# The second experts taken in an order that the token counts set

### What is the reference?

```python
N_EXPERTS = 32
TOP_K = 4
D_EXPERT = D_MODEL      # 1024
...
    logits = (xt @ router_w + router_b).astype(jnp.float32)
    top_v, top_e = lax.top_k(logits, TOP_K)
    gate = jax.nn.softmax(top_v, axis=-1)
...
    def expert_block(args):
        rows, e = args
        xb = xt[rows]
        hb = xb @ w1[e] + b1[e]
        g, u = hb[:, :D_EXPERT], hb[:, D_EXPERT:]
        g = jnp.minimum(g, SWIGLU_LIMIT)
        u = jnp.clip(u, -SWIGLU_LIMIT, SWIGLU_LIMIT)
        glu = g * jax.nn.sigmoid(g * SWIGLU_ALPHA)
        return ((u + 1.0) * glu) @ w2[e] + b2[e]
...
    out = jnp.zeros((N, D), y.dtype).at[row_tok].add(y * row_w[:, None].astype(y.dtype))
```

### What was edited?

The first two experts keep their places. VectorE sorts the other 30 by token count (a key of 32 times the count plus the expert's number, in four rounds of the eight largest), and fills two tables on one partition: `sizes`, the class of the expert at each place, and `column_of`, its column in `rank` and `combine`. The 15 largest stand at the third, fifth, ... place in falling order, the 15 others at the fourth, sixth, ... place, also in falling order, so that the expert with the fewest tokens is the last. SyncE and VectorE read the table for each expert; TensorE reads only `sizes`, as before.

```diff
+            def expert_at(p):
+
+                return sp.value_load(column_of[0:1, bass.ds(p + 1, 1)], min_val=1, max_val=NE2) - 1
+
             def pair2(i, wait_of, first=False):
 
                 for k in range(12):
+                    if k % 6 == 0:
+                        e = k // 6 if first else expert_at(2 * i + k // 6)
                     if k % 6 == 0 and not first:
 
                         sp.wait_ge(PD, wait_of(k))
-                        sp.dma_start(b1q[0:97:32, k // 6], b1e[bass.ds(8 * i + 4 * (k // 6), 4), :])\
+                        sp.dma_start(b1q[0:97:32, k // 6], b1e[bass.ds(4 * e, 4), :])\
                             .then_inc(sem(f"b1_loaded{k // 6}"), 16)
-                    expert2((j + k) % RING, k % 6, 2 * i + k // 6, wait_of(k))
+                    expert2((j + k) % RING, k % 6, e, wait_of(k))
...
+            sp.wait_ge(sem("experts_ordered"), 1)
...
-            def picks(b, e, buf):
+            def picks(b, e, buf, after=None):
 
                 slots = iota if b == 1 else slots_of[:, bass.ds(size_of(dve, e) * P, P)]
+                at = e + 1 if b == 1 else column(dve, e + 1)
+                if after is not None:
+                    dve.wait_ge(PD, after)
                 for t in range(NT):
-                    ins = v.tensor_scalar(pick[:, buf, t], slots, rank[:, t, bass.ds(e, 1)], None, ALU.is_equal)
+                    ins = v.tensor_scalar(pick[:, buf, t], slots, rank0[:, t, bass.ds(at, 1)], None, ALU.is_equal)
...
+            def experts_ordered():
+
+                for r in range(4):
+                    c = slice(8 * r, 8 * r + 8)
+                    src = keys[r % 2]
+                    link(v.max(out=by_count[:, c], in_=src))
+                    link(v.max_index(out=expert_by_count[:, c], in_max=by_count[:, c], in_values=src))
+                    if r < 3:
+                        link(v.match_replace(out=keys[1 - r % 2], in_to_replace=by_count[:, c], in_values=src,
+                                             imm_value=-1.0))
+                link(v.tensor_tensor(out=by_count[:, 0:2], in0=by_count[:, 0:2], in1=fixed_key, op=ALU.subtract))
...
+                for table, c in ((sizes, 0), (column_of, 1)):
+                    v.tensor_copy(table[0:1, 3:32:2], class_and_column[:, c, 2:17])
+                    ins = v.tensor_copy(table[0:1, 4:33:2], class_and_column[:, c, 17:32])
+                link(ins, "experts_ordered")
+
             ranks(NE2, "rk2")
             start_experts(2)
...
             dve.sem_inc(sem("outputs_added2"), 1)
+            experts_ordered()
```

More of the change, by code:

```diff
@@ L103, in build @@
         comb = comb0[:, :, 1:33]
-        rank = sb("rank", NT * 33).rearrange("p (t e) -> p t e", t=NT)
+        rank0 = sb("rank", NT * 34).rearrange("p (t e) -> p t e", t=NT)
+        rank = rank0[:, :, 1:34]
         sizes = sb("sizes", 34, mybir.dt.int32)
@@ L432, in build @@
         sum2 = rt_s[:, 192:194]
+        I32 = mybir.dt.int32
+        column_of = lamv[0:1, 0:34].bitcast(I32)
+        keys = [lamv[0:1, 40:72], lamv[0:1, 72:104]]
+        by_count = lamv[0:1, 104:136]
+        expert_by_count = lamv[0:1, 136:168].bitcast(U32)
+        class_and_column = lamv[0:1, 168:232].rearrange("p (c e) -> p c e", c=2)
+        key_first = sub_g[0:1, 0:32]
+        fixed_key = sub_g[0:1, 32:34]
         n_vec, n_small, n_p = 11, 19, 24
@@ L451, in size_of, with column @@
             return eng.value_load(sizes[0:1, bass.ds(e + 1, 1)], min_val=0, max_val=4)
+        def column(eng, e):
+            return eng.value_load(column_of[0:1, bass.ds(e, 1)], min_val=0, max_val=NE2)
         def looped(eng, start, end):
@@ L1425, in ranks @@
                     over_96 = rank[0:1, 0, 0:n]
+                    v.scalar_tensor_tensor(out=keys[0], in0=count, scalar=32.0, in1=key_first, op0=ALU.mult, op1=ALU.add)
                     v.tensor_scalar(some, count, float(H4), -2.0, ALU.is_gt, ALU.mult)
@@ L1484, in start_experts, with add_outputs @@
                 dve.sem_inc(sem(f"ys_ready{b}"), 1)
-            def add_outputs(b, e, dst):
+            def add_outputs(b, e, dst, at):
                 dve.wait_ge(sem(f"scattered{b}"), e + 1)
@@ L1492, in add_outputs @@
                                                      in0=ps[2 + t][:, 512 * h:512 * h + 512],
-                                                     scalar=comb0[:, t, bass.ds(e, 1)],
+                                                     scalar=comb0[:, t, bass.ds(at, 1)],
                                                      in1=dst[:, t, 512 * h:512 * h + 512], op0=ALU.mult, op1=ALU.add)
@@ L1517, in _ @@
                     dve.sem_inc(sem("sg_free"), 1)
-                    add_outputs(1, e, X)
+                    add_outputs(1, e, X, e)
                     dve.wait_ge(sem("outputs_added1"), e + 1)
-            add_outputs(1, n1_exp, X)
+            add_outputs(1, n1_exp, X, n1_exp)
             dve.wait_ge(sem("outputs_added1"), n1_exp + 1)
@@ L1646, in _ @@
             routing_ahead(NE2, 1.0)
+            link(v.memset(rank0[:, :, 0:1], -1.0))
+            link(v.tensor_copy(key_first, io32[0:1]))
+            for e, key in enumerate((2.0 ** 21, 2.0 ** 20)):
+                link(v.memset(key_first[:, e:e + 1], key))
+                link(v.memset(fixed_key[:, e:e + 1], key))
+            for c in range(3):
+                link(v.memset(column_of[:, c:c + 1], c))
+            link(v.memset(column_of[:, 33:34], 0))
             link(v.memset(ACC, 0.0))
@@ L1678, in _, with more_than @@
             link(v.tensor_tensor(out=lg2, in0=lg2, in1=over(m16[:, :, 0:1], [P, NT, 32]), op=ALU.subtract), "route2_exp")
+            def experts_ordered():
[8 more added lines that the diff above has]
+                link(v.tensor_tensor(out=by_count[:, 0:2], in0=by_count[:, 0:2], in1=fixed_key, op=ALU.subtract))
+                some, over_96 = keys[0], keys[1]
+                def more_than(n):
+                    return 32.0 * n + 31.5
+                v.tensor_scalar(some, by_count, more_than(H4), -2.0, ALU.is_gt, ALU.mult)
+                link(v.tensor_scalar(over_96, by_count, more_than(S96), 2.0, ALU.is_gt, ALU.mult))
+                v.scalar_tensor_tensor(out=some, in0=by_count, scalar=more_than(H2), in1=some, op0=ALU.is_gt, op1=ALU.add)
+                link(v.scalar_tensor_tensor(out=over_96, in0=by_count, scalar=more_than(P), in1=over_96, op0=ALU.is_gt,
+                                            op1=ALU.add))
+                link(v.tensor_copy(class_and_column[:, 1], expert_by_count))
+                v.tensor_tensor(out=class_and_column[:, 0], in0=over_96, in1=some, op=ALU.subtract)
+                link(v.tensor_scalar(class_and_column[:, 1], class_and_column[:, 1], 1.0, None, ALU.add))
+                for table, c in ((sizes, 0), (column_of, 1)):
+                    v.tensor_copy(table[0:1, 3:32:2], class_and_column[:, c, 2:17])
+                    ins = v.tensor_copy(table[0:1, 4:33:2], class_and_column[:, c, 17:32])
+                link(ins, "experts_ordered")
             ranks(NE2, "rk2")
@@ L1721, in hidden2, with outputs_of_all @@
                 ins.then_inc(sem("hidden_ready2"), 1)
-            def outputs_of_all(e):
+            def outputs_of_all(e, at):
                 dve.wait_ge(PD, 6 * e + (base_pd2 + 6))
@@ L1728, in outputs_of_all @@
                         v.scalar_tensor_tensor(out=ACC[:, t, 512 * h:512 * h + 512], in0=ps[2 + t][:, 512 * h:512 * h + 512],
-                                               scalar=comb0[:, t, bass.ds(e + 1, 1)],
+                                               scalar=comb0[:, t, bass.ds(at, 1)],
                                                in1=ACC[:, t, 512 * h:512 * h + 512], op0=ALU.mult, op1=ALU.add)
@@ L1735, in _ @@
                     e = 2 * i + k
-                    dve.wait_ge(PD, 6 * e + (base_pd2 + 1))
-                    picks(2, e + 1, 1 - k)
+                    picks(2, e + 1, 1 - k, after=6 * e + (base_pd2 + 1))
                     def body(w):
@@ L1741, in body @@
                         dve.wait_ge(sem("hidden_ready2"), e + 1)
-                        add_outputs(2, e, ACC)
+                        add_outputs(2, e, ACC, column_before)
                         if w == T:
                             dve.wait_ge(sem("outputs_added2"), e + 2)
-                            outputs_of_all(e)
+                            outputs_of_all(e, own_column)
+                    column_before, own_column = column(dve, e), column(dve, e + 1)
                     by_class2(dve, size_of(dve, e), body)
@@ L1757, in last_rows @@
                 dve.wait_ge(sem("last_scattered"), t + 1)
+                at = column(dve, NE2)
                 for h in range(2):
                     c = slice(512 * h, 512 * h + 512)
-                    link(v.scalar_tensor_tensor(out=ACC[:, t, c], in0=ps[2 + t][:, c], scalar=comb0[:, t, NE2:NE2 + 1],
```

(1 more changed line is left out.)

### What did one profiled run look like?

How to read it: one execution, slowest core, us unless ns; L and a number is a source line. 1 busy time by engine, 2 the same in 40 slices (tenths; PEclk the granted TensorE clock), 3 DMA queues, 4 the chain that set the end, 5 groups by cost and what they waited for, 6 DMA issues and landing times.

```text
span 2131.8 us, 27912 instructions
## 1 busy us (share of the span) xinstructions
PE 1897.8 (89%) x10445; PEld 1010.2 (47%) x10446; DVE 573.0 (27%) x1121; ACT 386.8 (18%) x700; POOL 9.2 (0%) x25
## 2 busy tenths in 40 slices
PE   8999998999998998999877898989989778888786
PEld 6674545666655785554433334333444323333333
DVE  2374533222215024341421212121122212211213
ACT  1222202222121014431111101111111111111101
POOL 1000000000000000000000000000000000000000
PEclk9999999999999999999989899999999998999998
DMA  8764256999975363112569997798999999999980
GB/s 284 273 225 166 83 197 219 369 376 375 371 270 196 101 232 122 60 60 79 211 257 415 416 415 320 281 418 354 415 416 413 414 415 413 415 405 416 416 347 20
DMA packets 175508, 620.85 MB, mean 291 GB/s; under 512 B 12254, under 2 KB 21149, under 8 KB 142537
## 3 DMA queue, kind: packets, MB, share of 16 engines
q1 hardware_dynamic: 174896, 616.90, 74.4%
q10 hardware_dynamic: 408, 0.74, 0.1%
HBM read 616.56 MB, written 1.05 MB: 290 GB/s over the span
## 4 chain that ended last, share of the span: by engine, by line
PE 77%; DMA 14%; issue 4%; DVE 3%; ACT 2%; ACTq 0%; DVEq 0%; SPq 0%
DMA ring<-exp_w 14%; PE pairs L2213 13%; PE pairs L1817 11%; PE pairs L1808 7%; PE pairs L2134 5%; PE pairs L2313 4%; PE pairs L2342 4%; PE pairs L2370 4%; PE pairs L2333 3%; PE pairs L1870 3%; PE pairs L2062 3%; PE pairs L2163 3%; PE pairs L2299 2%; PE pairs L2216 2%; PE pairs L2358 2%
## 5 line engine op out<-in xcount | busy, mean ns | idle before, releaser
L2213 PE MATMUL pairs<-ring,r_at 128*32 128x512 f32 (+1 forms) x2176 | 354.6, 655 | 82.5 <-DMA ring<-exp_w 43.3
L2213 PEld LDWEIGHTS pairs<-ring,r_at 128*32 128x32 f32 (+1 forms) x2176 | 87.4, 123 | 239.4 <-issue 227.5
L1817 PE MATMUL pairs<-ring,x_T 128*128 128x512 f32 (+1 forms) x416 | 158.3, 537 | 2.1 <-ACT x_T L917 1.5
L2313 PE MATMUL pairs<-ring,r_big 128*32 128x512 f32 (+1 forms) x896 | 123.4, 595 | 32.4 <-issue 32.4
L1808 PE MATMUL pairs<-x_T,ring 128*128 128x256 f32 x656 | 146.6, 385 | 6.1 <-DVEq L1043 5.4
L1808 PEld LDWEIGHTS pairs<-x_T,ring 128*128 128x128 f32 x656 | 126.1, 193 | 25.2 <-DVEq L1043 6.0
L1476 DVE TENSOR_SCALAR r_big<-r_u,rank 128x128 f32 x66 | 15.9, 283 | 447.4 <-PE pairs L2181 421.9
L2342 PEld LDWEIGHTS pairs<-r_big,r_mix 128*128 128x128 f32 x1056 | 125.4, 195 | 18.6 <-issue 18.6
L2370 PE MATMUL pairs<-r_at,r_big 128*128 128x512 f32 x256 | 126.1, 638 | 8.4 <-issue 8.2
L2342 PE MATMUL pairs<-r_big,r_mix 128*128 128x128 f32 x1056 | 125.7, 278 | 2.6 <-DVE r_big L1476 2.6
L2134 PE MATMUL pairs<-ring,r_at 128*64 128x256 f32 x1024 | 113.3, 379 | 1.7 <-ACT r_at L860 1.7
(11 more groups left out here) (390 smaller groups left out, 1950.8 us busy)
## 6 DMA issues: line engine op xcount, KB each, us to landing
ring<-exp_w SPq DMA_DIRECT2D x192, 2048.0 KB, 20.4
ring<-w_in SPq DMA_DIRECT2D x23, 2048.0 KB, 9.0
ring<-w_gate SPq DMA_DIRECT2D x16, 2048.0 KB, 11.5
ring<-w_up SPq DMA_DIRECT2D x16, 2048.0 KB, 13.6
ring<-w_down SPq DMA_DIRECT2D x16, 2048.0 KB, 9.7
ring<-mod_w SPq DMA_DIRECT2D x12, 2048.0 KB, 14.7
ring<-w_out SPq DMA_DIRECT2D x4, 2048.0 KB, 7.7
ring<-w_branch SPq DMA_DIRECT2D x3, 2048.0 KB, 11.0
```

The costliest lines, as they stand in the source:

```text
L1817: ins = mm(out[:, t, 0:n], xT[:, k, P * t:P * t + P], w[:, k, c0:c0 + n], start=(k == 0), stop=(k == nk - 1 and bias is None))
L2213: mm(out, stat(k), w_[:, k % 2, 512 * q:512 * q + 512], start=(k == 0), stop=False)
L2313: ins = mm(ps[2][w * x:w * x + w, 512 * o_:512 * o_ + 512], HTF[:, at:at + w], w_[:, f, 512 * o_:512 * o_ + 512], start=(half == 0 and f % ...
```

### What were the times without the change?

| what | value |
|---|---|
| median of 3 runs (lowest to highest) | 2128.97 us (2120.64 to 2130.69) |
| span of the profiled execution | 2131.8 us |
| TensorE matmul busy over the span | 1897.8 us (89%) |
| VectorE busy, ScalarE busy | 573.0 us (27%), 386.8 us (18%) |
| bytes moved, mean rate | 620.85 MB, 291 GB/s |
| highest rate in a slice or window | 416 to 418 GB/s |
| chain of waits, whole span | TensorE 77%, DMA 14%, issue 4%, VectorE 3% |
| first matmul of the first expert's up product | 1080.9 us |
| GB/s in the 40 us windows from 1200 to 1480 us | 414, 417, 289, 393, 261, 416, 351 |
| GB/s in the windows from 1480 to 2040 us | 399, then 401 to 417 |
| GB/s in 2040 to 2080 and 2080 to 2132 us | 309, 21 |
| first clamp of the up product (L1706), pieces by rows and columns | 64x512 x25, 128x512 x9, 128x1024 x1 |

### Faster or slower?

New time over old: 1.0053, so slower.

| | time, median (lowest to highest) | ratio to the kernel before, 95% interval |
|---|---|---|
| before, runs beside the changed kernel | 2129.09 us (2120.64 to 2132.88), 6 runs | |
| changed kernel | 2140.78 us (2135.95 to 2149.68), 6 runs | 1.0053 [1.0031, 1.0076] |
| changed kernel, taken again in a second group | 2141.92 us (2131.83 to 2153.69), 7 runs | 1.0078 [1.0049, 1.0108] |

The change makes the kernel slower by 0.5 to 0.8%: 12 to 13 us by the medians, 11 to 17 us by the ratios. The page of the profiled execution of the changed kernel: busy times, the transfer rate in 40 slices, and the chain of waits by engine.

The account below looks back on a forecast made before the run. Weight loads were taken to bound the second experts, TensorE only on large ones. A tail 35 us shorter and 28 us more DMA idle, with a free sort, gave -7 us, so 2122 us; range 2106 to 2138.

Parts of the forecast that it names:

- two large terms: Second experts: 35 us less tail after the last load, against 28 us given back by more DMA idle; sum -7 us.
- What bounds the stage: Second experts: weight loads set the pace, 30.3 us per expert at 416 GB/s; TensorE takes longer only on large experts.
- The tail: After the last load: a 32-row expert last leaves about 8 us instead of 43 with the 128-row one, 35 us less.
- The crowd costs 28 us: Third to ninth expert: large ones alternate with 32-row ones, so DMA idles about 60 us instead of 32.
- The forecast's own terms: Third to ninth expert: TensorE needs about 289 us, loads 212, the ring absorbs some 14; idle put at about 60 us.
- The sort and the look-ups cost nothing: Beside the first expert's matmuls: the sort's some 25 small VectorE operations cost nothing; look-ups got no term.
- The strongest way to the other side: Each crowded pair loses 4 us more by code loading and lower clock: idle 76 us, about 2138 us; slower given 0.13.

### Why was the prediction wrong?

The forecast was 2122 us, 7 us less than before, as the sum of two large terms: a shorter tail (-35) and more idle time of the transfers (+28). The time came out at 2140.8 us, 11.7 more. The main cause: the order crowds the one 128-row and the three 96-row experts into the third to ninth place, with only one 32-row expert between two of them. The weights come at up to 416 GB/s into a ring that holds one expert, and while TensorE works on a large expert the ring fills and the transfers stop (inside the 128-row expert there are 3 us at 0 GB/s with TensorE busy throughout). In those seven experts 72.8 us of transfer time were lost; the old order lost 35.6 us around its three 96-row experts. That gives back more than the small last expert saves. With the same sort and the same last expert, but the four large ones seven places apart, the kernel took 2110.9 us, 30 less than the changed kernel and 25 less than with the same sort and the old order. A smaller part of the miss, some 5 us, is what the sort and the look-ups cost, which the forecast put at nothing.

Point by point:

- *What bounds the stage* (loads of 30.3 us for each expert, TensorE only on large experts): right. The transfers ran at 287 to 293 GB/s during the 96-row experts of the crowd, and at 412 to 413 well behind it.
- *The tail, from the landing of the last load to the end of the last down product, shrinks by 35 us* because a 32-row expert is last: nearly right. The last down product ended 39 us after the last load before, and 7 us after it now: 32 us. I had taken the loads of the kernel before to end at 2070 us; the last of them ran at half rate and landed at about 2075.
- *The crowd costs 28 us, since the DMA engines idle 60 us instead of 32*: this is the step that failed, in its size. It was 73 against 36 in those stretches, and with the rest of the stage (13 against 10, reckoned in the same way from the windows between the first up product and the last load) 40 us more. The forecast's own terms gave 289 - 212 - 14 = 63 us, not 60. The other 10 us are two terms that were mis-sized. The seven experts took 293.9 us instead of 289, since the 128-row one took 59.5 (58 assumed) and the 96-row ones 51.7, 52.4 and 52.2 (50.6 assumed); most of that is TensorE starting them at a lower clock (lines in the last section). And their 42 loads take 212 us, so the ring took up 293.9 - 72.8 - 212 = 9 us, not 14; no run shows why.
- *The sort and the look-ups cost nothing*: wrong, though the sign did not hang on it. With the sort and the look-ups but the old order the kernel took 2135.7 and, taken again, 2134.8 us, 1.0036 and 1.0038 times the kernel before. In the trace 0.7 us stand ahead of the first gather and 2.3 us behind the last down product; in both places VectorE reads column numbers with nothing left to hide behind (about 1.5 of the 2.3 us). With the sort left out and the look-ups kept it took 2129.5 us beside 2129.2 of the kernel before; so the sort seems to cost some 5 us, but that is at the edge of the noise, and in the trace its 4.5 us lie beside matmuls. How it costs time stays open.
- *The strongest way to the other side*, each crowded pair losing more by code loading and a lower clock (76 us idle, 2138 us), is near to what happened (73 us). The lower clock shows in the trace, as most of the 5 us by which the seven experts took longer than assumed; code loading was not tested.

The two large terms nearly cancel: -35 and +28 in the forecast, -32 and +40 as measured. So an error of 12 us in one of them turned the sign, from -7 to +8. With the 128-row expert back at the end and the smallest one in its place at the front, the kernel took 2147.5 us, 1.0079 times the kernel before, against 1.0053 and 1.0078 for the changed kernel. At the front the 128-row expert costs 26 us of lost transfers, at the end 28 us of tail: the trade that the forecast counted as a gain is close to even.

Between the two profiled executions the difference is only 6.7 us (2138.5 - 2131.8): 7.6 more in the experts' stretch, 2.3 more behind it, and 3.2 less ahead of it. Each is one execution. In the runs that have both on record the time lies 1.7 to 3.0 us above the span, so the profiled execution of the kernel before took some 2134 us (an estimate), about 5 above its median, while that of the changed kernel was at its median. The part ahead of the stretch varies by itself: in the seven profiles of the changed kernel and its variants, whose code there is the same, the first up product began at 1074.2 to 1089.4 us. And the 7.6 us aren't firm either: in a second, faster execution of the changed kernel (2135.0 us) the stretch took 1033.6 us, 0.8 more than before. What is firm are the timed ratios and the lost transfer time, 72.8 and 68.3 us in the two executions against 35.6 to 37.3 with the old order.

### What carries over to other kernels?

When loads through a small ring bound a stage and some pieces of the work take longer than their loads, the order should spread these pieces so that the ring runs down between two of them. Sorting by size and alternating one large with one small did not do that here: such a pair took 77 to 86 us against 60.6 for its two loads. Put the smallest piece last, but count where the largest goes instead. And when a forecast is the difference of two terms of 30 us or more, its range has to be as wide as the errors of both.

### What did the runs show of the hardware?

- The last load of 2 MB, alone in flight, got half the rate. In the kernel before, the stretch from 2065 to 2080 us moved (209 + 190 + 8) x 5 = 2.0 MB, about one load, in three windows of 5 us, with the DMA engines busy for a share of 0.51 and 0.47 in the first two; in the 5 us before, it was 402 GB/s at a share of 0.99. In the kernel with the 128-row expert back at the end the last load again ran at 210 GB/s and 0.51. If that holds for any load that is alone, a ring with one free slot costs rate before it is full; no run isolates this.
- The loads of the second experts ran at 415 to 417 GB/s for hundreds of microseconds. The Trainium skill, "DMA: Bandwidth & Descriptors", section Specifications, gives 435 GB/s as the ceiling of the fabric, and this case stays below it. It gives about 358 GB/s as the HBM limit of a core, reckoned as half of what two cores share; this core, running alone, went beyond it.
- The times of one kernel follow the granted clock: the changed kernel took 2135.95 us in a run with a mean granted clock of 0.952 and 2149.68 us in one with 0.942. The chain of the changed kernel shows what a slow restart costs. After stretches of 2.8 and 0.9 us without work for TensorE the first sixteen matmuls of the 128-row expert took 10.16 us, at a mean granted clock of 0.70, and the next sixteen 6.87 us at 1.00:

```profile
1124.42 2.77 issue
1127.19 0.45 PE pairs L2456 x2
1127.66 0.38 ACT r_big L913
1128.05 0.94 issue
1128.98 10.16 PE pairs L2288 x16
1139.15 6.87 PE pairs L2294 x16
```

In the first 96-row expert of the crowd the first slot's 32 matmuls took 8.20 us after 4.9 us without work, at a mean clock of 0.66, and the next slot's 5.44 us at 1.00:

```profile
1209.97 4.91 issue
1214.89 8.20 PE pairs L2278 x32
...
1223.20 5.44 PE pairs L2278 x32
```

The Trainium skill, "TensorE: Matmul & The Clock Gate", section "What's actually happening", says that the idle array is held at 1.2 GHz and that activity releases it to 2.4 GHz. The traces agree: 6.87 and 5.44 us are the level of 2.4 GHz (a clock of 1.00), and 10.16 and 8.20 us are stretches that began at 1.2 GHz, behind the waits.

- One read of a table entry by VectorE takes two pieces on its path, 0.32 and 0.20 us. In the last rows of the changed kernel, where nothing runs beside it, each read adds 0.75 us to the chain with what stands around it; the reads of VectorE and SyncE elsewhere did not show in the transfer rates (351 GB/s around the large experts of the old order, with and without them).
